# Nine weight slots, output tiles ahead of modulation part 3, and moved norm factors and silus in a one-layer diffusion backbone

**Trace summary.** How to read it: one execution, slowest core, us unless ns; L and a number is a source line. 1 busy time by engine, 2 the same in 40 slices (tenths; PEclk the granted TensorE clock), 3 DMA queues, 4 the chain that set the end, 5 groups by cost and what they waited for, 6 DMA issues and landing times.

```text
span 720.3 us, 9537 instructions; the slowest of 8 cores (716.3 to 720.3 us)
## 1 busy us (share of the span) xinstructions
PE 607.8 (84%) x3100; PEld 275.1 (38%) x3100; DVE 475.3 (66%) x559; ACT 403.9 (56%) x498; POOL 143.1 (20%) x177
## 2 busy tenths in 40 slices
PE   0356786986269989999999999999999999999992
PEld 0122232454113434444444444434644443444441
DVE  1255989799496658968997889755053457789113
ACT  1447689877932578756555446464243476766311
POOL 2001000100100100322232202101011028876202
PEclk9997897998657999999999999999999999999997
DMA  8997813591996534785334545996539466999923
GB/s 182 222 196 203 125 26 58 78 167 20 186 194 206 78 45 83 111 144 93 62 60 73 95 74 149 154 159 108 99 58 154 81 118 96 210 211 155 166 42 116
DMA packets 23335, 87.46 MB, mean 121 GB/s; under 512 B 2805, under 2 KB 3061, under 8 KB 22264
## 3 DMA queue, kind: packets, MB, share of 16 engines
q0 software_dynamic: 18720, 63.58, 54.7%
q1 hardware_dynamic: 4568, 23.27, 10.2%
HBM read 144.11 MB, written 6.30 MB: 209 GB/s over the span
## 4 chain that ended last, share of the span: by engine, by line
PE 52%; DVE 18%; ACT 10%; issue 9%; DMA 9%; DVEq 1%; POOL 0%; ACTq 0%; POOLq 0%
PE psum_all L738 17%; PE psum_all L789 8%; DMA sb_wring<-wada 5%; PE psum_all L889 5%; DVE ft_p L1660 4%; DMA sb_wring<-win 3%; PE psum_all L493 3%; PE psum_all L875 3%; PE psum_all L668 3%; PE psum_all L725 2%; PE psum_all L545 2%; DVE ft_p L1663 2%; PE psum_all L852 2%; PE psum_all L530 2%; DVE ft L1597 1%
## 5 line engine op out<-in xcount | busy, mean ns | idle before, releaser
L738 PE MATMUL psum_all<-h,sb_wring 128*128 128x512 bf16 x768 | 169.8, 379 | 5.0 <-DVE xres L1478 2.1
L738 PEld LDWEIGHTS psum_all<-h,sb_wring 128*128 128x128 bf16 x768 | 74.4, 98 | 97.5 <-issue 10.4
L1194 ACT ACTIVATE ft<-psum_all,sb_pp 128x1024 f32<-128x1024 f32 x48 | 57.4, 1200 | 55.4 <-PE psum_all L738 55.3
L1597 DVE SCALAR_TENSOR_TENSOR ft<-psum_all,sb_pp,ft 128x1008 f32<-128x1008 f32 x48 | 60.7, 1264 | 23.1 <-ACT ft L1194 23.0
L1600 DVE SCALAR_TENSOR_TENSOR ft<-psum_all,sb_pp,ft 128x1008 f32<-128x1008 f32 x48 | 60.9, 1268 | 5.0
L789 PE MATMUL psum_all<-hid,sb_wring 128*128 128x512 bf16 x240 | 53.3, 379 | 0.9 <-DVE hid L1587 0.9
L451 PE MATMUL psum_all<-sb_csil,sb_wring 128*128 128x2 bf16 x384 | 12.2, 164 | 47.8 <-DMA sb_wring<-wada 34.9
L1660 DVE SCALAR_TENSOR_TENSOR ft_p<-psum_all,sb_pp,ft_p 128x510 f32<-128x510 f32 x48 | 35.7, 744 | 16.2 <-ACT ft_p L1261 16.2
L358 POOL DMA_DIRECT2D sb_wring<-wup x36 | 20.0, 555 | 122.7 <-PE psum_all L668 45.7
L875 PE MATMUL psum_all<-h_p,sb_wring 128*128 128x512 bf16 x192 | 42.6, 379 | 1.4 <-DVE ft_p L1663 1.4
L875 PE MATMUL psum_all<-h_p,wring 128*128 128x512 bf16 x192 | 42.2, 379 | 1.2 <-DVE ft_p L1663 1.2
(11 more groups left out here) (192 smaller groups left out, 1059.2 us busy)
## 6 DMA issues: line engine op xcount, KB each, us to landing
sb_wring<-wup POOLq DMA_DIRECT2D x36, 512.0 KB, 7.5
sb_wring<-wada POOLq DMA_DIRECT2D x24, 512.0 KB, 13.4
x<-xs SPq DMA_DIRECT2D x4, 2048.0 KB, 17.1
sb_wring<-wdn POOLq DMA_DIRECT2D x19, 384.0 KB, 12.7
sb_wring<-win POOLq DMA_DIRECT2D x14, 512.0 KB, 14.6
wring<-wup POOLq DMA_DIRECT2D x12, 512.0 KB, 9.3
wring<-wdn POOLq DMA_DIRECT2D x13, 384.0 KB, 13.9
xres<-xs SPq DMA_DIRECT2D x4, 1024.0 KB, 19.5
```

The lines of the kernel that those rows point to most:

```text
L738: ins = pe.matmul(ps[:, b + t, :], lhsT=wcol(s, k, h), rhs=h2[:, k, cols(t)], start=k == 0, stop=k == 7)
L1194: act.activation(out=ft[:, o, h, :], in_=wide(b), func=AF.Identity, bias=pp[:, pcols("fb", fc)], scale=pp[:, pcols("fw", 48 + fc)]).then_i ...
L1597: dve.scalar_tensor_tensor(out=sv[:, :, 1:64], in0=pv[:, :, 0:63], scalar=pp[:, pcols("fw", fc)], in1=sv[:, :, 1:64], op0=ALU.mult, op1=AL ...
```

**Timings so far.**

| what | value |
|---|---|
| time, median of 3 | 721.35 us |
| profiled execution, time / span | 721.86 / 720.3 us |
| spans of the 8 cores | 716.3 to 720.3 us |
| TensorE busy (PE) | 607.8 us, 84% |
| VectorE busy (DVE) | 475.3 us, 66% |
| ScalarE busy (ACT) | 403.9 us, 56% |
| GpSimd busy (POOL) | 143.1 us, 20% |
| chain that ended last | PE 52%, DVE 18%, ACT 10%, issue 9%, DMA 9% |

**Task.**

```python
def layer(x, mod, h0_fwd, h0_bwd, p, grid):
    sh1, sc1, g1, sh2, sc2, g2 = jnp.split(mod, N_MOD, axis=-1)   # silu(c) @ w_ada + b_ada
    h = rms_norm(x, p["norm1"]) * (1 + sc1) + sh1
    o, hf, hb = mixer(h, h0_fwd, h0_bwd, p)
    x = x + g1 * o
    h = rms_norm(x, p["norm2"]) * (1 + sc2) + sh2
    x = x + g2 * conv_ffn(h, p, grid)
    return x, hf, hb

def mixer(h, h0_fwd, h0_bwd, p):
    z = h @ p["w_in"]
    xr, yr, u, v = jnp.split(z, [LRU_WIDTH, 2 * LRU_WIDTH, 2 * LRU_WIDTH + SGU_WIDTH], axis=-1)
    xc = dw_conv(xr, p["lru_conv_w"], p["lru_conv_b"], LRU_CONV_LEFT)
    hf, hb = ...                        # gated linear scans over positions, forward and backward
    o_lru = jax.nn.gelu(yr) * (hf + hb)
    s = jnp.einsum("gpq,bnqgc->bnpgc", p["sgu_ws"], vc) + ...     # vc: gelu(v) in chunks of 128
    o_sgu = jax.nn.gelu(u) * s
    o = jnp.concatenate([rms_norm(o_lru, p["g_lru"]), rms_norm(o_sgu, p["g_sgu"])], axis=-1)
    return o @ p["w_out"], hf[:, -1], hb[:, 0]

def conv_ffn(h, p, grid):
    z = dw_conv(h @ p["ffn_up"], p["ffn_conv_w"], p["ffn_conv_b"], FFN_CONV_LEFT)
    g, val = jnp.split(z, 2, axis=-1)
    return (jax.nn.silu(g) * val) @ p["ffn_down"]
...
y_prompt = rms_norm(xp, final_norm)
y_sample = rms_norm(xs, final_norm)
```

**Change tried.**

- The descriptor scratch of the software DMA queue is 4096 bytes per partition, and the ring has 9 slots (15 later) in place of 6 (12); the look-ahead of the loads follows the number of slots.
- The four tiles of w_out are loaded ahead of units 16 to 19 of w_ada. TensorE runs modulation part 3 after output block (1, 7), into bank 7, in place of between the spatial gatings 1 and 2; VectorE's part of it and norm2's scale move behind the residual of block (1, 7).
- The prompt's x is loaded after output block (1, 7) in place of after the last sum of the gating's norm.
- ScalarE multiplies xres by the last norm's factors right after each square in `sq_f`, in place of during the prompt's up-projection.
- The prompt's silu of block j-1 is run between the two evacuations of block j.

```diff
--- before.py
+++ after.py
@@ -11,7 +11,6 @@
 
 D = 1024
 T = 512
-NSLOT = 6
 EPS = 1e-6
 
 _off = {}
@@ -40,6 +39,7 @@
         return self.h, self.v.get(key, 1)
 
 ON_POOL = (3, 5, 7, 9, 11, 13, 15, 17)
+SCRATCH = 4096
 W = 1024
 
 MODG = 4
@@ -49,7 +49,7 @@
          ("y", 3): B, ("u", 0): A, ("u", 1): H, ("u", 2): G, ("u", 3): B, ("v", 2): A, ("v", 3): H, ("v", 0): B, ("v", 1): A}
 
 SQDVE = 2
-NSLOT, NSLOT2 = 6, 12
+NSLOT, NSLOT2 = 9, 15
 MODB = 7
 
 MODS = [(0, 8), (8, 12), (12, 16), (16, 20), (20, 24)]
@@ -120,7 +120,7 @@
 
 
 def _build(sigs, ring):
-    nc = bass.Bass("TRN2", target_bir_lowering=False)
+    nc = bass.Bass("TRN2", target_bir_lowering=False, dynamic_dma_scratch_size=SCRATCH)
     es = ExitStack()
 
     def dram(name, shape, kind="ExternalInput", dt=F32):
@@ -295,7 +295,7 @@
             for t in (1, 0):
                 sp.dma_start(out=xres[:, ks, cols(t)], in_=xs_d[t].rearrange("p (k t) -> p k t", t=T)[:, ks, :]).then_inc(
                     *x_in["r%d" % half].up(t, 16))
-        sp.wait_ge(*p_norm.at(("s", 3)))
+        sp.wait_ge(*p_out.at((1, 7)))
         sp.dma_start(out=flat(x_p), in_=xp_d).then_inc(*x_in["p"].up("x", 16))
         sp.wait_ge(*p_up.at((NUP - 1, 1)))
         sp.dma_start(out=flat(xres_p), in_=xp_d).then_inc(*x_in["rp"].up("x", 16))
@@ -317,7 +317,7 @@
 
     wseq = [wada_d[u] for u in range(8)] + [win_d[0], win_d[1], win_d[2], win_d[3]] + [wada_d[u] for u in range(8, 12)]
     wseq += [win_d[4], win_d[5], wada_d[12], wada_d[13], win_d[6], win_d[7], wada_d[14], wada_d[15]]
-    wseq += [wada_d[u] for u in range(16, 20)] + [wout_d[m] for m in range(4)]
+    wseq += [wout_d[m] for m in range(4)] + [wada_d[u] for u in range(16, 20)]
     wseq_up = [wup_d[j] for j in range(NUP)]
     wseq += wseq_up[0:4] + [wada_d[u] for u in range(20, 24)] + wseq_up[4:6] + [win_d[0]] + wseq_up[6:7] + [win_d[1]] + wseq_up[7:]
 
@@ -327,7 +327,7 @@
     wseq += wseq_up + [wdn_d[m] for m in range(16)]
 
 
-    n_few = next(i for i, w in enumerate(wseq) if w is wdn0) + 5
+    n_few = next(i for i, w in enumerate(wseq) if w is wdn0) + NSLOT - 1
     slots = [(i % NSLOT, i - NSLOT if i >= NSLOT else None) for i in range(n_few)]
     for i in range(n_few, len(wseq)):
         k = i - n_few
@@ -357,7 +357,7 @@
                 n_el = wseq[i].shape[-1]
                 pool.dma_start(out=slot(s)[:, 0:n_el], in_=wseq[i]).then_inc(*w_in_slot[s].up(i, 16))
 
-        def use(n, ahead=5):
+        def use(n, ahead=NSLOT - 1):
 
             ring.taken += n
             load(ahead)
@@ -369,18 +369,20 @@
         pool.wait_ge(*x_in[0].at("x"))
         use(1, 3)
         pool.dma_start(out=wsT[:].rearrange("p a b -> p (a b)"), in_=ws_d).then_inc(*sgu_in.up("ws", 16))
-        load(5)
+        load(NSLOT - 1)
         use(3)
         for u in range(4):
             use(1)
-        use(2, 5)
+        use(2)
         for u in range(2):
             use(1)
-        use(2, 4)
-        for u in range(6):
+        use(2)
+        for u in range(2):
             use(1)
-        use(4, 4)
-        use(2, 4)
+        use(4)
+        for u in range(4):
+            use(1)
+        use(2)
 
 
         for j in range(NUP):
@@ -646,7 +648,6 @@
         pe.wait_ge(*sgu_in.at("ws"))
         sgu(0)
         sgu(1)
-        mods(3)
         sgu(2)
         sgu(3)
         sums_s()
@@ -677,6 +678,10 @@
         for t, m in [(1, 6), (1, 7)] + [(0, m) for m in range(8)]:
             out(t, m, range(4, 8))
             out(t, m, range(4))
+            if (t, m) == (1, 7):
+                bank(MODB, (v_mod, (3, 1)))
+                for u in range(16, 20):
+                    mod(u, MODB)
             if (t, m) == (0, 1):
                 sums_n2(1, 6)
 
@@ -1204,6 +1209,8 @@
             if m >= 3:
                 act.wait_ge(*p_norm.at(("f", m - 3)))
             act.activation(out=sqf[:, m % 3, :], in_=xres[:, m, :], func=AF.Square).then_inc(*a_sq.up(("f", m)))
+            act.activation(out=xres[:, m, :], in_=xres[:, m, :], func=AF.Copy, scale=pp[:, pcols("fnorm", m)]).then_inc(
+                *a_fin.up(m))
 
         def pgelu(name, sg, m, dst):
             act.wait_ge(*sg.at(("p", m)))
@@ -1250,6 +1257,9 @@
                            bias=modT[:, 24 + k, 1:2]).then_inc(*a_h2.up(("p", k)))
         sq_f(7)
 
+        def psilu(j):
+            act.wait_ge(*v_tap.at(("p", j, 0, 1)))
+            act.activation(out=ft_p[:, j % 3, 0, :], in_=ft_p[:, j % 3, 0, :], func=AF.Silu).then_inc(*a_silu.up(("p", j)))
 
         for j in range(NUP):
             o = j % 3
@@ -1260,14 +1270,11 @@
                 act.wait_ge(*p_up.at(("p", j, h)))
                 act.activation(out=ft_p[:, o, h, :], in_=ps[:, b, :], func=AF.Identity, bias=pp[:, pcols("fb", fc)],
                                scale=pp[:, pcols("fw", 48 + fc)]).then_inc(*a_tap.up(("p", j, h)))
-            act.wait_ge(*v_tap.at(("p", j, 0, 1)))
-            act.activation(out=ft_p[:, o, 0, :], in_=ft_p[:, o, 0, :], func=AF.Silu).then_inc(*a_silu.up(("p", j)))
-            if j in FINAL:
-                k = FINAL.index(j)
-                act.activation(out=xres[:, k, :], in_=xres[:, k, :], func=AF.Copy, scale=pp[:, pcols("fnorm", k)]).then_inc(
-                    *a_fin.up(k))
+                if h == 0 and j:
+                    psilu(j - 1)
             if j == 1:
                 rstd(("f",), ("f", 7), wide(6), float(D), rsf[:])
+        psilu(NUP - 1)
 
         act.activation(out=tmpl[:, 0:1], in_=pp[:, pcols("one")], func=AF.Ln).then_inc(*a_set.up("ln"))
         for k in range(8):
@@ -1462,8 +1469,6 @@
             if c == 2:
                 sgu(0)
                 sgu(1)
-                mod(3, MODG)
-        scale(w2, 32, "norm2")
         normed()
         dve.wait_ge(*a_rstd.at(("l",)))
         for m in range(4):
@@ -1486,8 +1491,12 @@
 
         for m in range(8):
             res(1, m)
+        mod(3, MODB)
+        dve.wait_ge(*v_mod.at((3, 1)))
+        scale(w2, 32, "norm2")
         for m in range(4):
             res(0, m)
+        dve.wait_ge(*v_mod.at(("norm2", 1)))
         dve.wait_ge(*a_rstd.at(("n2", 1)))
         for k in range(8):
             nb(1, k)
```

**Effect.** The edit saved 0.6% of the run time.

The changed kernel takes 716.78 us (median of 6 runs, 715.62 to 718.36) beside 721.36 us of the kernel before. The ratio is 0.994, 95% interval 0.9923 to 0.9958: 4.6 us faster, where 716.2 us was forecast. One run of the kernel before (805.68 us) and two of a later variant (774.53 and 798.02 us) were disturbed on some of the cores; the comparisons leave them out.

A forecast was written before the change was run, and what follows sets the result against it. VectorE was taken to set the pace ahead of the output projection, TensorE to be the limit inside it. Terms -6.8 + 2.0 + 3.1 - 3.4 = -5.1 us gave 716.2 us, 8 times in 10 between 713.5 and 719.5.

The forecast's parts named there:

- The scans: Ahead of the output projection: modulation part 3 leaves, VectorE goes straight on without its 6.76 us stand; 6.8 us off the path.
- The small matmuls in the output projection: Modulation part 3's 64 small matmuls come back in the output projection, where TensorE is the limit; 2.0 us on the path.
- The copies of the last norm's factors: Moved into the down-projection; three copies of 1.13 us stand before the u gelus, putting back about 3.1 us.
- The prompt's up-projection: ScalarE freed of eight copies and of standing for VectorE's taps; TensorE wins at most its two waits, 3.4 us.
- The slower side: Second up tile lands behind the prompt's x; first up-projections wait some 7 us, giving about 726 us; slower 0.05.

**Why the prediction was right, and where a step of it was not.**

**The main cause of the gain: the last two of four weight tiles no longer waited for slots, and ScalarE no longer held up the prompt's up-projection.** The change won 4.6 us, 721.36 to 716.78 us. By stages (means of the 8 cores) it won 5.8 us up to the last scan and 4.1 + 1.2 us in the prompt's up- and down-projection, and gave back 3.4 us in the latent down-projection, 2.2 us in the output projection and 1.4 us in the latent up-projection. With 0.1 us in between, the sum is -4.0 us, which is also the difference of the mean spans.

**The scans, -6.8 us forecast: right in size, wrong in what did it.** The prediction said that VectorE goes straight on because modulation part 3 leaves its place between the gatings. VectorE's stand did vanish, and the last scan began 5.8 us earlier, less than 6.8 because the 6.76 us were those of core 0, the longest; over the 8 cores the stand was 4.0 to 6.8 us, 5.5 in the mean. But with part 3 put back into its old place and the nine slots kept, the last scan began at 202.0 us, not at 207.4, and VectorE had no wait for part 3. The slots did it: with six, two of the four tiles were issued only at 179.88 and 180.71 us, when the v projection let go of its slots; with nine the last was issued at 154.81 us. The prediction did not ask what the slots would do on their own. The new order of the tiles with six slots was not tried.

**The small matmuls in the output projection, +2.0 us forecast: right, and not the whole price.** They took 1.6 us there and the stage grew by 2.2 us, from 34.4 to 37.2 us over the cores to 38.0 to 38.6 us. What was missed is TensorE's clock. In every kernel TensorE stands idle for 2.1 us, for VectorE's residual, before the first up-projection. Where part 3 was in the output projection, matmuls behind that stand ran at the 1.2 GHz level (8 of them took 2.88 us in the changed kernel's profile, with part 3 back 1.89 us), and the latent up-projection took 188.8 us, within 0.1, on 39 of 40 cores in five profiled executions (187.2 on the other). Where it was not, that stage took 186.7 to 187.1 us on 17 of 24 cores in three executions and 188.5 us on 7. With part 3 put back and the slots kept, the kernel took 714.99 us beside 719.66 us of the changed kernel on the same chip. So the new place of part 3 is a loss of 4.7 us (4.1 by the ratios to the kernel before) inside a change that wins. Of these, 1.9 us are the output projection and 1.5 us the latent up-projection, of which the latent down-projection gives 0.3 us back; 1.3 us lie ahead of the last scan and may be a difference between executions. That the clock falls there because of the small matmuls is not shown: where in time the stand lies moved with them, and neither was tried alone.

The Trainium skill, "TensorE: Matmul & The Clock Gate", Part 1, says that the clock is gated by recent activity, on a window that runs free of the kernel's start. The traces agree as far as they go: the same stand of 2.1 us, followed by the same 8 matmuls, is seen with the fall (2.88 us) and without it (1.89 us).

**The copies of the last norm's factors, now in the latent down-projection stage, +3.1 us forecast: near.** TensorE's wait for the u gelu grew by 3.36 - 0.70 = 2.7 us, and the stage by 3.4 us. On 6 of the 8 cores it took 138.2 us, 2.7 us above the 135.5 us that is usual before; on core 2 it took 140.9 us, because the 16 matmuls behind the longer wait took 6.37 us and not 3.61. With the copies alone put back the stage was 1.8 us shorter than in the changed kernel and still 1.6 us longer than before. That remainder is the clock again: with copies and silus both put back, so that the stage's instructions were as before, 7 of 8 cores were still at 137.0 to 137.2 us, and on all seven 4 matmuls behind the prompt's gating took 1.91 us and not 1.02. The size is thus 2.7 us by the wait, and the clock can add or hide another 1.6 or 2.7 us.

**The prompt's up-projection, -3.4 us forecast: too small, and two causes taken as one.** It won 4.1 us, and 1.2 us more in the down-projection behind it. The forecast added the two waits of TensorE, 2.6 and 0.8 us; the up-projection lost 1.5 us more than the list of waits puts down to the taps, and the down-projection 0.4 us more than its one wait. Of the 1.5 us, 1.1 lie in the busy time of the same 384 matmuls, 84.8 us before and 83.7 us without the waits between them; the rest was not followed. More important, the copies and the silus are two ways to the same gain. With the silus alone moved the stage took 83.3 us, with the copies alone moved 83.4 us, with neither 87.4 us. With either, TensorE is the limit of that stage, so adding the other wins nothing there, and of the two the copies have a price. With the copies put back and the silus kept the kernel took 716.71 us, ratio 0.9915 to the kernel before on its chip; with the silus put back and the copies kept it took 717.83 us, ratio 0.9932, which is not told apart from the 0.994 of the whole change.

**The slower side did not come.** The second up tile was forecast, at worst, to land late behind the prompt's x. It is issued at 235.20 us, and TensorE waits for no up tile. Nor does the smaller descriptor scratch show: the issue of an up tile takes 552 ns in the profile, 555 ns before.
The total was right in part by luck, because misses cancelled: 1.0 us less won up to the last scan, and 0.2, 1.4 and 0.3 us more given back in the output projection, the latent up-projection and the latent down-projection, against 1.9 us more won at the prompt's end.

**What to carry to other kernels.**

When an engine waits for a weight tile, find what held its slot. Here three more slots took the stand away, and moving the consumer to a stretch where TensorE is the limit cost 4.7 us for nothing; here the small matmuls were better placed where TensorE stood idle anyway. Two ways of relieving the same engine do not add once another engine is the limit: try each alone, and drop the one that has a price.

**What was not expected of the hardware.**

The latent up-projection takes one of two lengths, about 186.8 or 188.6 us, with the same instructions, by whether the clock is at its 1.2 GHz level behind the 2.1 us stand ahead of it. The latent down-projection with the prompt's mixer shows a step of 1.6 us too (135.5 or 137.1 us with the copies out of it). A change elsewhere can bring one of these on in nearly all cores at once (137.1 us on one core of 8 before, on seven with part 3 moved and the copies and silus as before), and a fall that is avoided in one stage can come in the next. A step of 1.6 us is as large as some terms of a sum made from waits.
